# The expert branch moved behind TensorE's program, and the wide expert pass taken unit by unit over four banks

## The diff under test

TensorE's program now begins the expert stage with a conditional branch: the common branch and the rest of the network follow directly, and the general branch lies behind the last matmul of the program, from where it jumps back; at the end of the rest TensorE jumps over it. The other engines keep their branches as they were. In the wide pass each gate and up unit is used for both halves of the hidden width in succession, into four banks (gate in 4 and 5, up in 6 and 7), and is counted as done when the next unit begins. The two gate halves are turned ahead of the last two up units, which are taken half by half; the up halves are turned behind them, into banks 5 and 4. The selection of the next expert is turned in the middle of the down product, and the next expert's tokens behind it. ScalarE and VectorE follow the new order, with a second pair of buffers for the gate and up values.

```diff
@@ -232,8 +232,8 @@
         hT = [reg(3072 + 512 * w, 4, WIDE) for w in range(2)]
         gA = [reg(4096, 512), reg(10320, 512)]
         uA = [reg(4608, 512), reg(10832, 512)]
-        ge = reg(5120, 512)
-        ue = reg(5632, 512)
+        ge = [reg(5120, 512), gA[1]]
+        ue = [reg(5632, 512), uA[1]]
...
-            def select_T(n, frees):
+            def select_T(n, frees, bank):
 
                 pe.wait_ge(M["selg_ready"], n + 1)
                 for tk in range(2):
-                    mm = pe.matmul(PS[7][:, tk * P:(tk + 1) * P], selg[:, tk, :], tb("ident"), start=True,
+                    mm = pe.matmul(bank[:, tk * P:(tk + 1) * P], selg[:, tk, :], tb("ident"), start=True,
...
@@ -772,6 +772,18 @@
 
             def await_expert_unit(e, j):
                 pe.wait_ge(landed[expert_slot(j)], e * 16 + 16 * expert_loads(j))
+
+            def turn_wide(n, w, kind):
+
+                pe.wait_ge(M[("g_ready", "u_ready")[kind]], nth(n, w))
+                if kind:
+                    pe.wait_ge(M["sig_in"], nth(n, 1))
+                    if w:
+                        pe.wait_ge(M["xgt_ready"], nth(n + 1, 0))
+                for c in range(4):
+                    mm = pe.transpose(PS[4 + (w ^ kind)][:, c * P:(c + 1) * P],
+                                      (gA, uA)[kind][w][:, c * P:(c + 1) * P], tb("ident"))
+                mm.then_inc(M[("tg_mm", "tu_mm")[kind]], 1)
...
@@ -835,32 +847,42 @@
                 turn_tokens(n, 1)
                 pe.wait_ge(M["xs_ready"], nth(n, 1))
                 mm = None
+                def gate_up(j, kk, w):
+
+                    kind, k = j // 4, 2 * (j % 4) + kk
+                    mm = pe.matmul(PS[4 + 2 * kind + w][:, :], xw[:, k, :],
+                                   ring[:, expert_slot(j), D * kk + 512 * w:D * kk + 512 * (w + 1)],
+                                   start=(k == 0), stop=(k == C - 1))
+                    if k == C - 1:
+                        mm.then_inc(M[("g_mm", "u_mm")[kind]], 1)
+                    return mm
+
+                for j in range(6):
+                    await_expert_unit(e, j)
+                    for kk in range(2):
+                        for w in range(2):
+                            mm = gate_up(j, kk, w)
+                            if frees and j and kk == w == 0:
+                                mm.then_inc(S["units_done"], 1)
+                turn_wide(n, 0, 0)
+                turn_wide(n, 1, 0)
                 for w in range(2):
-                    for kind in range(2):
-                        if w:
-                            pe.wait_ge(M[("g_ready", "u_ready")[kind]], nth(n, 0))
-                        for j in range(4 * kind, 4 * kind + 4):
-                            if w == 0:
-                                await_expert_unit(e, j)
-                            for kk in range(2):
-                                k = 2 * (j % 4) + kk
-                                mm = pe.matmul(PS[4 + kind][:, :], xw[:, k, :],
-                                               ring[:, expert_slot(j), D * kk + 512 * w:D * kk + 512 * (w + 1)],
-                                               start=(k == 0), stop=(k == C - 1))
-                                if frees and w and j and kk == 0:
-                                    mm.then_inc(S["units_done"], 1)
-                        mm.then_inc(M[("g_mm", "u_mm")[kind]], 1)
-                    if w:
-                        pe.wait_ge(M["h_ready"], nth(n, 0))
-                    turn(n, w, 0)
-                    turn(n, w, 1)
+                    for j in (6, 7):
+                        if w == 0:
+                            await_expert_unit(e, j)
+                        for kk in range(2):
+                            mm = gate_up(j, kk, w)
+                            if frees and kk == 0 and j == 6 + w:
+                                mm.then_inc(S["units_done"], 1)
+                turn_wide(n, 0, 1)
                 pick_tokens(n + 1, 0)
-                turn_tokens(n + 1, 0)
-                pe.wait_ge(M["h_ready"], nth(n, 1))
-                select_T(n, False)
-                pe.wait_ge(M["selT_ready"], n + 2)
+                turn_wide(n, 1, 1)
+                pe.wait_ge(M["h_ready"], nth(n, 0))
                 for j in range(8, 12):
                     await_expert_unit(e, j)
+                    if j == 10:
+                        pe.wait_ge(M["h_ready"], nth(n, 1))
+                        select_T(n, False, PS[4])
                     for kk in range(2):
                         f = 2 * (j - 8) + kk
                         for h in range(2):
@@ -871,6 +893,8 @@
                                 mm.then_inc(S["units_done"], 1)
                 mm.then_inc(M["y_mm"], 1)
 
+                turn_tokens(n + 1, 0)
+                pe.wait_ge(M["selT_ready"], n + 2)
                 pe.wait_ge(M["y_ready"], n + 2)
                 for c in range(C):
                     mm = pe.matmul(PS[c // 2][:, (c % 2) * T:(c % 2 + 1) * T], yS[:, c * P:(c + 1) * P],
@@ -884,29 +908,23 @@
 
             pe.wait_ge(S["flag_ready"], 1)
             most = pe.value_load(flag[0:1, 0:1], min_val=0, max_val=T)
-            with pe.If(most > WIDE):
-                first_tokens()
-                with pe.Fori(0, E) as e:
-                    for b in range(BLOCKS):
-                        pe.wait_ge(M["xs_ready"], nth(e * BLOCKS + b, 0))
-                        wide_pass(e * BLOCKS + b, e, b == BLOCKS - 1)
-                pe.wait_ge(M["y_ready"], E * BLOCKS + 1)
-                pe.wait_ge(M["selT_ready"], E * BLOCKS + 1)
-                scatter_halves(E * BLOCKS, 0)
-                scatter_halves(E * BLOCKS, 1)
-            with pe.Else():
-                first_tokens()
-                with pe.Fori(0, E) as e:
-                    pe.wait_ge(M["xs_ready"], nth(e, 0))
-                    with pe.If(tokens_of(e) < NARROW + 1):
-                        narrow_pass(e, e)
-                    with pe.Else():
-                        wide_pass(e, e, True)
-                    pe.nop()
-                pe.wait_ge(M["y_ready"], E + 1)
-                pe.wait_ge(M["selT_ready"], E + 1)
-                scatter_halves(E, 0)
-                scatter_halves(E, 1)
+            entry = pe.bass.cur_bb
+            pe.br_cond(most > WIDE, "pe_general", "pe_common")
+            pe.bass.switch_bb("pe_common", parent=entry)
+            first_tokens()
+            with pe.Fori(0, E) as e:
+                pe.wait_ge(M["xs_ready"], nth(e, 0))
+                with pe.If(tokens_of(e) < NARROW + 1):
+                    narrow_pass(e, e)
+                with pe.Else():
+                    wide_pass(e, e, True)
+                pe.nop()
+            pe.wait_ge(M["y_ready"], E + 1)
+            pe.wait_ge(M["selT_ready"], E + 1)
+            scatter_halves(E, 0)
+            scatter_halves(E, 1)
+            pe.br("pe_rest")
+            pe.bass.switch_bb("pe_rest", parent=entry)
...
@@ -1189,6 +1207,20 @@
             ffn(1)
 
             assert AT["ffn1"] + 3 * NG == N_UNITS
+            pe.br("pe_done")
+
+            pe.bass.switch_bb("pe_general", parent=entry)
+            first_tokens()
+            with pe.Fori(0, E) as e:
+                for b in range(BLOCKS):
+                    pe.wait_ge(M["xs_ready"], nth(e * BLOCKS + b, 0))
+                    wide_pass(e * BLOCKS + b, e, b == BLOCKS - 1)
+            pe.wait_ge(M["y_ready"], E * BLOCKS + 1)
+            pe.wait_ge(M["selT_ready"], E * BLOCKS + 1)
+            scatter_halves(E * BLOCKS, 0)
+            scatter_halves(E * BLOCKS, 1)
+            pe.br("pe_rest")
+            pe.bass.switch_bb("pe_done", parent=entry)
...
-            def selected(n):
+            def selected(n, bank):
                 act.wait_ge(M["selT_mm"], n + 1)
-                f(selgT, PS[7][:, 0:T], ACT.Copy).then_inc(M["selT_ready"], 1)
-
-            def halves(n, w):
+                f(selgT, bank[:, 0:T], ACT.Copy).then_inc(M["selT_ready"], 1)
+
+            def halves(n):
 
                 for kind in range(2):
                     name, dst = (("g", gA), ("u", uA))[kind]
-                    act.wait_ge(M[f"{name}_mm"], nth(n, w))
-                    f(dst[w], PS[4 + kind][:, :], ACT.Copy).then_inc(M[f"{name}_ready"], 1)
-                act.wait_ge(M["sig_in"], nth(n, w))
-                f(sg, ge, ACT.Sigmoid, scale=1.702).then_inc(M["sig_ready"], 1)
+                    act.wait_ge(M[f"{name}_mm"], nth(n, 0))
+                    f(dst[0], PS[4 + kind][:, :], ACT.Copy).then_inc(M[f"{name}_ready"], 1)
+                act.wait_ge(M["sig_in"], nth(n, 0))
+                f(sg, ge[0], ACT.Sigmoid, scale=1.702).then_inc(M["sig_ready"], 1)
+
+            def wide_halves(n):
+
+                for w in range(2):
+                    act.wait_ge(M["g_mm"], nth(n, w))
+                    f(gA[w], PS[4 + w][:, :], ACT.Copy).then_inc(M["g_ready"], 1)
+                for w in range(2):
```

(64 more changed lines are left out.)

## The program it belongs to

```python
def moe_ffn(xn, w_router, b_router, w_gate, b_gate, w_up, b_up, w_down, b_down):
    logits = (xf @ w_router + b_router).astype(jnp.float32)
    top_v, top_i = lax.top_k(logits, TOP_K)
    gates = jax.nn.softmax(top_v, axis=-1).astype(xn.dtype)
    ...
    def expert_block(args):
        xb, e = args
        g = xb @ w_gate[e] + b_gate[e]
        u = xb @ w_up[e] + b_up[e]
        g = jnp.minimum(g, SWIGLU_LIMIT)
        u = jnp.clip(u, -SWIGLU_LIMIT, SWIGLU_LIMIT)
        glu = g * jax.nn.sigmoid(SWIGLU_ALPHA * g)
        return ((u + 1.0) * glu) @ w_down[e] + b_down[e]
    ...
    y_rows = y_rows * row_gate[:, None]
    out = jax.ops.segment_sum(y_rows, row_tok, num_segments=T + 1)[:T]
```

## The kernel as it stood

| what | value |
|---|---|
| time, median of 3 runs (lowest to highest) | 2140.27 us (2140.13 to 2140.76) |
| profiled execution: its own time, span of the profile | 2141.08 us, 2139.3 us |
| TensorE: matmul busy, weight loads busy | 2073.1 us (97%), 1307.6 us (61%) |
| VectorE, ScalarE busy | 569.8 us (27%), 403.1 us (19%) |
| DMA, mean over the span | 263 GB/s |
| granted TensorE clock, mean | 0.993 |

### Its profile

The page is one execution under the profiler, slowest core; times in us unless marked ns, Lnnn a source line. Parts: engine busy times, 40 slices in busy tenths (PEclk is TensorE's granted clock), DMA queues, the critical chain, the costliest instruction groups (busy, mean ns, idle before and its releaser), DMA issues. The chain is left out here.

```text
span 2139.3 us, 26280 instructions
## 1 busy us (share of the span) xinstructions
PE 2073.1 (97%) x9730; PEld 1307.6 (61%) x9731; DVE 569.8 (27%) x1251; ACT 403.1 (19%) x776; POOL 6.1 (0%) x23
## 2 busy tenths in 40 slices
PE   8999899999999999999999999999999999999999
PEld 7677333333343344333333676888888886888888
DVE  4633111111111121111111457221000794220001
ACT  3431122111211221221111122220000222310000
POOL 0000000000000000000000000000000000000000
PEclk9998899999999999999999999999999999999999
DMA  8254799999989998999999833424344433334420
GB/s 323 79 192 180 282 412 422 422 422 422 422 338 410 422 371 338 423 422 422 422 422 422 358 116 118 177 99 154 143 155 157 160 126 128 118 113 146 155 79 20
DMA packets 78302, 562.26 MB, mean 263 GB/s; under 512 B 8832, under 2 KB 9216, under 8 KB 10144
## 3 DMA queue, kind: packets, MB, share of 16 engines
q1 hardware_dynamic: 77328, 554.94, 65.3%
q0 software_dynamic: 912, 6.42, 0.7%
HBM read 557.14 MB, written 4.19 MB: 262 GB/s over the span
## 5 line engine op out<-in xcount | busy, mean ns | idle before, releaser
L424 PE MATMUL bank<-xn,ring 128*128 128x256 f32 x2144 | 470.2, 380 | 0.9 <-ACT B L1199 0.6
L798 PE MATMUL bank<-ring,B 128*64 128x512 f32 x1920 | 431.1, 599 | 24.7 <-DMA ring<-in_stream 18.0
L424 PEld LDWEIGHTS bank<-xn,ring 128*128 128x128 f32 x2144 | 407.6, 190 | 61.9 <-issue 5.6
L1199 ACT ACTIVATE B<-bank 128x512 f32<-128x512 f32 (+3 forms) x294 | 152.6, 530 | 1205.0 <-PE bank L424 425.8
L798 PEld LDWEIGHTS bank<-ring,B 128*64 128x64 f32 x1920 | 131.7, 137 | 302.1 <-issue 238.3
L817 PE MATMUL bank<-ring,B 128*64 128x512 f32 x960 | 212.6, 595 | 0.0
L1116 PE MATMUL bank<-B,ring 128*128 128x256 f32 x704 | 155.2, 379 | 0.0
L1116 PEld LDWEIGHTS bank<-B,ring 128*128 128x128 f32 x704 | 133.8, 190 | 18.2
L817 PEld LDWEIGHTS bank<-ring,B 128*64 128x64 f32 x960 | 66.3, 137 | 125.0 <-issue 125.0
L1961 DVE TENSOR_TENSOR B<-bank,mbias 128x512 f32<-128x512 f32 x34 | 23.5, 691 | 412.2 <-PE bank L783 412.2
L424 PE MATMUL bank<-xg,ring 128*128 128x256 f32 x416 | 99.3, 393 | 10.8 <-DMA ring<-in_stream 9.4
(11 more groups left out here) (309 smaller groups left out, 1486.1 us busy)
## 6 DMA issues: line engine op xcount, KB each, us to landing
ring<-in_stream SPq DMA_DIRECT2D x524, 1024.0 KB, 14.6
mem_kv<-ring POOLq DMA_DIRECT2D x2, 1024.0 KB, 7.0
B<-mem_kv POOLq DMA_DIRECT2D x2, 1024.0 KB, 6.2
xT<-in_x SPq DMA_DIRECT2D x1, 1024.0 KB, 4.9
ring<-in_mem SPq DMA_DIRECT2D x1, 1024.0 KB, 17.8
mem_kv<-xg POOLq DMA_DIRECT2D x1, 1024.0 KB, 4.1
xg<-mem_kv POOLq DMA_DIRECT2D x1, 1024.0 KB, 5.4
out_y<-xT SPq DMA_DIRECT2D x4, 256.0 KB, 2.3
```

What stands on the lines that cost most here:

```text
L424: mm = pe.matmul(dst[:, m, :], tile(u, m * C + k), rhs[:, k, :], start=(k == 0), stop=(k == C - 1))
L798: mm = pe.matmul(PS[4 + kind][NARROW * h:NARROW * (h + 1), :], xs[:, k % 4, NARROW * (k // 4):NARROW * (k // 4 + 1)], ring[:, expert_slot( ...
L1199: return act.activation(out_, in_, fn, **kw)
```

## On the chip

Faster: a run takes 0.71% less time than it did.

The changed kernel took 2125.38 us (median of 4 runs, 2123.8 to 2126.2) against 2140.36 us before: 15.0 us or 0.7% less, ratio 0.9929 with a 95% interval of 0.9912 to 0.9946. The profiled execution took 2123.8 us with a span of 2122.0 us. It is the fastest of the four, and the profiled execution of before, at 2141.08 us, lies above its median; so the spans differ by 17.3 us, 2.3 us more than the medians.

What follows compares the result with a forecast made beforehand. The weight stream was taken to limit the expert stage except at its two ends; 3.2 us at the entry plus 3.2 for two wide passes minus 0.3 for a jump gave 6.1 us less, 2134.2 us, range 2130.5 to 2139.5.

Steps and rivals of the forecast that it cites:

- The jump at the entry: Before the first expert pass, TensorE's jump over the general branch: 3.2 of 4.07 us idle time gone, warmer clock included.
- reading the flag: Before the first expert pass: this part of TensorE's 4.07 us idle time stays, so only 3.2 us go.
- little: Before the first expert pass: the small gain from a warmer clock, included in the 3.2 us.
- is absorbed by waits for weights: Expert stage: TensorE's gains other than before the first pass and inside the wide passes shorten nothing.
- The wide pass: Expert stage: with four banks, turns no longer wait for ScalarE; 1.6 us gained a pass, 3.2 for the two.
- The waits left over: In a wide pass, of 2.93 us: about 0.7 for tokens copied ahead of the last turn, 0.6 before the scatter.
- Units of weights coming free earlier in the wide pass: Wide passes: gives nothing more, as the weight ring was filled by the end of the pass anyway.
- The new jumps: At the end of TensorE's program, beside the tail in which the output is stored: a jump costing 0.3 us.
- feared as more: Rival: 4.07 us idle stays, jumps at loop's and program's end each cost about that; about 2145 us; slower given 0.09.

## Review

### Why the forecast had the direction and not the size

The forecast was 2134.2 us, 6.1 us less, in a range of 2130.5 to 2139.5; measured were 2125.38 us, 15.0 us less. The main cause is the place of the general branch: with it alone behind TensorE's program the kernel took 2129.24 us, 10.3 us less, and with the new wide pass alone 2135.59 us, 4.0 us less. With the general branch in front, TensorE had stood idle twice, for 4.07 us at the entry of the expert stage, where it jumps over that branch, and for 5.40 us behind the first narrow pass (the first expert, with at most 64 tokens), and a stretch at half clock followed each; all of this goes with the new place.

- **The jump at the entry, counted as 3.2 us with the clock included.** The place was right and the term too small. In the profiles the first pass begins 6.77 us earlier (214.19 instead of 220.96 us). The start of the matmuls that had waited moves by 3.88 us (212.54 to 208.66), so nearly the whole idle time goes: reading the flag, for which 0.9 us were kept back, costs nothing that shows. The other 2.9 us go with the clock. Behind the idle time before, the first group, eight matmuls, took 3.68 us, and 1.94 after; the granted clock from 208 to 219 us was 0.68 on average, part of it at 1.2 GHz, and 0.99 after, nearly all at 2.4 GHz. The forecast had taken this into its 3.2 us as "little".
- **What TensorE gains away from the start and the wide passes "is absorbed by waits for weights".** This step failed, and with it the second idle time fell out of the sum. It stood in the trace of before, 5.40 us behind the first narrow pass with nothing but issue to show, and the 64 matmuls behind it took 16.76 us instead of 13.95, again at a lower clock. The reasoning was that the stream of weights is the limit from the first pass on. But the stream can only load what TensorE has freed. During the gap it still ran at 404 GB/s (247.6 to 253.7 us), into slots of the weight ring freed by the first pass; behind it, while the 64 matmuls ran, it ran at 316 GB/s, and at 426 after the change. The gap therefore delays the stream as well, a few us later. Of the 8.3 us that this place gave (5.47 in the start of the second pass beyond the 6.77 of the first, and 2.81 in the 64 matmuls), 4.8 stayed at the first wide pass (11.55 - 6.77) and 3.5 were absorbed, if the 6.77 us of the first place are taken to last. Measured against the 422 GB/s of the stream further on, the slower stretches from 247.6 to 283.8 us cost it about 5 us (an estimate from their rates of 404, 316 and 393 GB/s), near the 4.8 that stayed.
- **Why a change of layout removes a gap in a loop that it does not touch.** The loop over the experts is the same. When the general branch was left in front but emptied to one instruction, so that TensorE still jumped but not far, the kernel took 2128.77 us and neither gap was there; when the new wide pass was put on the old layout, gaps of 4.79 and 4.74 us were there. So the second gap comes and goes with the long jump at the entry. That the jump causes it, and not the other place that the loop's code then has in the program, was not separated: in all four kernels without the gap the loop stands right behind the entry. In the kernel before, a packet on the queue "instruction" arrived inside each of the two gaps. The Trainium skill, "Runtime: NRT & Kernel Launch", section "Instruction fetch mechanics", says that instructions are fetched ahead in sequence and that a taken branch to a page not yet there waits for its fetch. The trace agrees at the entry, with packets and idle times of 4.07 and 4.79 us for the long jump, and neither packet nor such a gap for the short one. At the second gap a packet tells less, since without the long jump one arrives there too and TensorE runs on; which code was missing there, if any, was not isolated.
- **The wide pass (of an expert with more than 64 tokens), counted as 1.6 us.** Right in kind and too small: each pass became 2.19 us shorter (58.80 to 56.61 us). The waits left over were forecast at 0.7 and 0.6 us and are 0.70 and 0.83 us, so 1.4 us of idle time went. The other 0.8 us stand in no idle row. By the starts in the timelines, waits left out, the small groups of turns take 2.95 us instead of 3.44, and the 96 long matmuls 41.31 instead of 41.57; why they are shorter was not isolated.
- **Units of weights coming free earlier in the wide pass, counted as nothing more.** No run speaks against it, although the longest wait of the weight loads for a free slot in the second wide pass fell from 22.8 to 9.4 us. On the old layout the new wide pass gave 4.0 us for two passes, no more than their own shortening of 4.4 us in the profiles, but the interval of about 3 to 7 us leaves room for a little; the stream behind the second wide pass ran at 418 GB/s against 409 before.
- **The new jumps, counted as 0.3 us and feared as more.** No row gave the size of 0.3 us, but at the program's end about that much appears: from the end of the last matmul to the end of the span there are 3.4 us before (2135.86 to 2139.3) and 3.8 after (2118.22 to 2122.0). It is 3.8 as well with only the branch moved, the other kernel with a jump there, and 3.4 in every kernel without one. A packet on the queue "instruction" comes in after the last matmul, and the last output transfer takes 2.6 us instead of 2.3 to land; that the one delays the other was not isolated. At the end of the expert stage TensorE goes on to the code right behind, and no gap was added. With the common branch first but the general one directly behind it, a gap of 4.39 us did appear there, and the kernel took 2134.96 us, 4.6 us less than before; at the distant end of the program the same branch is worth 10.3 us.

In the profiles 6.8 + 4.8 + 2 x 2.2 = 16.0 us are gained by the end of the stage. Behind it 1.7 us come that the forecast did not have: 20 equal matmuls took 4.56 instead of 6.25 us, at a granted clock of 1.00 instead of 0.72. With the 0.4 us lost at the end this makes the 17.3 us of the span; the medians differ by 15.0.

### What to carry to other kernels

Put code that is rarely run behind the end of an engine's program, not between a branch and the common path: a jump over it cost TensorE 4 to 5 us here at either end of the stage, a second gap of about 5 us came with it at the first turn of the loop behind it, and the lower clock behind each gap added nearly 3 us. Count every "issue" gap near a branch, not only the one at the branch, and the clock behind it. Before a gain is called absorbed by a transfer limit, look whether the transfers run at full rate there and right behind: a stream that waits for freed buffers passes a gap on, a little later.

### What was not expected of the hardware

The cost of a taken jump went with the code that it passed over: over one instruction it was not visible, over the general branch it was 4.07 to 4.79 us of idle time. A second gap stood further on: a loop of narrow and wide passes lost 4.74 to 5.40 us at its first turn in the two kernels with the long jump at the entry, and nothing in the four without it. Later turns of the loop show no such gap, with wide passes between them as well: in the kernel before no packet on an instruction queue arrived between 262 and 1190 us. And a jump at the very end, behind the last matmul, still went with a packet and with 0.4 us more at the end of the span.
